# Causal mask of a forgetting attention: added to the broadcast forget sums by GpSimd instead of by mask matmuls

**Profiler page.** One profiled execution on the slowest core, in us unless ns is written; L12 is line 12 of the kernel. 1 busy time (PEld: TensorE's weight loads), 2 busy tenths in 40 slices (PEclk: granted clock), 3 DMA queues, 4 the chain that ended last, 5 costly groups with the idle time before them and its releaser, 6 DMA issues. The chain is left out here.

```text
span 2213.5 us, 24090 instructions
## 1 busy us (share of the span) xinstructions
PE 2079.5 (94%) x9916; PEld 1687.0 (76%) x9916; DVE 995.9 (45%) x1360; ACT 680.0 (31%) x917; POOL 353.4 (16%) x279
## 2 busy tenths in 40 slices
PE   4999899999989999899999989998887999999988
PEld 3888788888867877678888877886554788888877
DVE  5656744554463454542222254234665332232343
ACT  2222222122233444232222224343333232223242
POOL 2202410001142010330001031010211110001120
PEclk8999799999999999999999987997887999999999
DMA  8554355655322321122233212220000233232230
GB/s 317 191 197 166 118 184 179 209 202 176 110 82 76 106 95 49 57 77 93 84 122 94 72 60 83 80 84 1 1 1 24 92 118 92 86 114 88 73 106 38
DMA packets 181195, 232.17 MB, mean 105 GB/s; under 512 B 5396, under 2 KB 162830, under 8 KB 181086
## 3 DMA queue, kind: packets, MB, share of 16 engines
q1 hardware_dynamic: 179344, 229.56, 31.4%
q10 hardware_dynamic: 1742, 1.08, 0.2%
HBM read 228.49 MB, written 2.13 MB: 104 GB/s over the span
## 5 line engine op out<-in xcount | busy, mean ns | idle before, releaser
L602 PE MATMUL bank<-operand_hi,w_hi 128*128 128x512 f32 x1592 | 630.1, 396 | 13.8 <-issue 7.8
L605 PE MATMUL bank<-operand_hi,w_lo 128*128 128x512 f32 x1592 | 627.6, 394 | 5.6 <-DVE w_lo L1593 5.6
L608 PE MATMUL bank<-operand_lo,w_hi 128*128 128x512 f32 x1592 | 627.6, 394 | 2.5 <-DVE operand_lo L1664 2.1
L1593 DVE TENSOR_TENSOR w_lo<-w_raw,w_hi 128x2048 fp32r<-128x2048 f32 (+2 forms) x170 | 369.4, 2174 | 574.0 <-ACT w_hi L1129 561.8
L1129 ACT ACTIVATE w_hi<-w_raw 128x2048 fp32r<-128x2048 f32 (+2 forms) x170 | 297.6, 1751 | 275.0 <-PE bank L608 167.3
L602 PEld LDWEIGHTS bank<-operand_hi,w_hi 128*128 128x128 f32 x1592 | 303.7, 191 | 78.9 <-issue 14.2
L605 PEld LDWEIGHTS bank<-operand_hi,w_lo 128*128 128x128 f32 x1592 | 303.8, 191 | 70.7 <-DVE w_lo L1593 7.6
L608 PEld LDWEIGHTS bank<-operand_lo,w_hi 128*128 128x128 f32 x1592 | 303.2, 190 | 71.2 <-DVE operand_lo L1664 5.4
L2261 POOL TENSOR_TENSOR hidden_lo<-scratch,hidden_hi 128x512 fp32r<-128x512 f32 x80 | 102.2, 1299 | 1018.4 <-DVE scratch L1751 809.7
L605 PE MATMUL bank<-hidden_hi,w_lo 128*128 128x512 f32 x656 | 255.9, 390 | 4.7 <-DVE w_lo L1593 4.7
L602 PE MATMUL bank<-hidden_hi,w_hi 128*128 128x512 f32 x656 | 257.6, 393 | 1.0 <-ACT w_hi L1129 1.0
(11 more groups left out here) (332 smaller groups left out, 2143.8 us busy)
## 6 DMA issues: line engine op xcount, KB each, us to landing
mod_raw<-in_w_ada_dram SPq DMA_DIRECT2D x42, 1024.0 KB, 5.6
w_raw<-in_ffn_w_gate_dram SPq DMA_DIRECT2D x22, 1024.0 KB, 5.3
w_raw<-in_ffn_w_up_dram SPq DMA_DIRECT2D x22, 1024.0 KB, 5.3
w_raw<-in_conv_w_in_dram SPq DMA_DIRECT2D x12, 1024.0 KB, 5.3
w_raw<-in_ffn_w_down_dram SPq DMA_DIRECT2D x16, 768.0 KB, 4.4
w_raw<-in_w_in_dram SPq DMA_DIRECT2D x12, 1024.0 KB, 5.4
w_raw<-in_w_gate_dram SPq DMA_DIRECT2D x11, 1024.0 KB, 5.3
w_raw<-in_w_up_dram SPq DMA_DIRECT2D x11, 1024.0 KB, 5.3
```

Source lines behind the costliest of these rows:

```text
L602: e.matmul(bank, wh[:, k, c], hi[k], start=first, stop=False)
L605: e.matmul(bank, wl[:, k, c], hi[k], start=False, stop=False)
L608: ins = e.matmul(bank, wh[:, k, c], lo[k], start=False, stop=stop and last)
L1593: e.tensor_tensor(w_lo[i % 2][:, 0:n], w_raw[i % 3][:, 0:n], w_hi[i % 2][:, 0:n].bitcast(F32), ALU.subtract).then_inc(*mark(lo_cut, "lo", i))
```

**Starting point.**

| what | value |
|---|---|
| time, median of 3 runs | 2216.82 us (2215.77 to 2216.9) |
| the profiled execution: time, span | 2215.31 us, 2213.5 us |
| PE busy over the span | 2079.5 us, 94% |
| DVE, ACT, POOL busy over the span | 995.9 us (45%), 680.0 us (31%), 353.4 us (16%) |
| 750 to 770 us: PE busy, POOL busy, granted clock | 20.00 us, 2.04 us, 1.00 |
| 770 to 790 us: PE busy, POOL busy, granted clock | 19.18 us, 2.03 us, 1.00 |
| 790 to 810 us: PE busy, POOL busy, granted clock | 20.00 us, 2.03 us, 1.00 |
| 810 to 830 us: PE busy, POOL busy, granted clock | 17.41 us, 2.03 us, 0.91 |
| waits of PE on DVE probabilities, 725 to 895 us | 4.0 us in 3, the longest 2.5 us |
| POOL tensor_tensor 128x512 (L2261), mean of 80 | 1299 ns |

**Reference program.**

```python
def forgetting_attention(h, w_q, k, v, log_fcum, w_o):
    q = (h @ w_q).reshape(bsz, s, N_HEADS, HEAD_DIM).transpose(0, 2, 1, 3) * (HEAD_DIM ** -0.5)
    for i in range(s // Q_BLOCK):                      # 4 blocks of 128 queries
        q0 = i * Q_BLOCK; kend = q0 + Q_BLOCK
        qb, kb, vb = q[:, :, q0:kend], k[:, :, :kend], v[:, :, :kend]
        logits = jnp.einsum("bhqd,bhkd->bhqk", qb, kb)
        logits = logits + log_fcum[:, :, q0:kend, None] - log_fcum[:, :, None, :kend]
        logits = jnp.where(kpos[None, :] <= qpos[:, None], logits, -jnp.inf)
        p = jax.nn.softmax(logits, axis=-1)
        outs.append(jnp.einsum("bhqk,bhkd->bhqd", p, vb))
    return concatenate(outs) @ w_o
```

**Change tried.** The mask matmuls of the scores are gone, and with them the table of pair masks, its load and its conversion. A head's forget sums are laid out in DRAM as a run of ten blocks of 128 (block row i has i + 1 blocks, so 1 + 2 + 3 + 4), written by four stores in place of one, and the broadcast load of a head carries 1280 columns in place of 512. POOL adds the mask to the four diagonal blocks of each head's run, two instructions of 128x256 a head, for pair p + 1 ahead of its divisions of pair p. DVE waits for the masked run in place of the loaded one. Probabilities and their transposes are packed into fewer columns, and ACT moves those of x = 2 by two instructions in place of one.

```diff
-        forget_sums = nc.dram_tensor("forget_sums", (FOX_HEADS, S), F32, kind="Internal").ap()
+        forget_sums = nc.dram_tensor("forget_sums", (FOX_HEADS, FOX_RUN), F32, kind="Internal").ap()
...
             def load_forget(p):
                 for s in due(seen, ("forget_stored",), ("fox_max", p - 2, 2) if p >= 2 else ("mods", len(SEGS) - 1)):
                     e.wait_ge(*s)
                 for hh in range(2):
-                    e.dma_start(fox_fb(p, hh), forget_sums[2 * p + hh:2 * p + hh + 1, :].to_broadcast((P, S))).then_inc(
+                    e.dma_start(fox_fb(p, hh), forget_sums[2 * p + hh:2 * p + hh + 1, :].to_broadcast((P, FOX_RUN))).then_inc(
...
-                    e.dma_start(forget_sums, minus_f[R, :]).then_inc(*mark(forget_stored, "forget_stored"))
+                    for n in range(TT):
+                        e.dma_start(forget_sums[:, fox_at(n):fox_at(n + 1)], minus_f[R, 0:(n + 1) * P]).then_inc(
+                            *mark(forget_stored, "forget_stored"))
...
-                        e.matmul(score_bank[hh][:, start:start + n], Q[p][r, i * P:(i + 1) * P], K[p][r, 0:n], start=start == 0, stop=False,
-                                 skip_group_check=True)
-                    start += n
-                start = 0
-                for i in FOX_TILES[x]:
-                    n = (i + 1) * P
-                    for half in range(2):
-                        for hh in range(2):
-                            r = slice(FOX_DIM * hh, FOX_DIM * hh + FOX_DIM)
-                            for s in due(seen, ("pair_masks",)):
-                                e.wait_ge(*s)
-                            ins = e.matmul(score_bank[hh][:, start + i * P:start + n], pair_r[r, half * P:(half + 1) * P],
-                                           pair_r[r, (2 + half) * P:(3 + half) * P], start=False, stop=half == 1, skip_group_check=True)
+                        ins = e.matmul(score_bank[hh][:, start:start + n], Q[p][r, i * P:(i + 1) * P], K[p][r, 0:n], start=start == 0,
+                                       stop=True, skip_group_check=True)
                     start += n
...
-                        for s in due(seen, ("score", p, x), ("forget", p), ("fox_turned", p - 1, x, 1) if p else ("pair_masks",)):
-                            e.wait_ge(*s)
-                        e.tensor_tensor_reduce(fox_probs(hh, i), score_bank[hh][:, start:start + n], fox_fb(p, hh)[:, 0:n], -1.0, 3.0e38,
+                        for s in due(seen, ("score", p, x), ("masked", p, hh, 1), ("fox_turned", p - 1, x, 1) if p else None):
+                            e.wait_ge(*s)
+                        e.tensor_tensor_reduce(fox_probs(hh, i), score_bank[hh][:, start:start + n], fox_run(fb_start(p, hh), i), -1.0, 3.0e38,
...
+            def fox_mask(p):
+                for hh in range(2):
+                    blocks = fox_fb(p, hh).rearrange("p (b c) -> p b c", c=P)
+                    for n, last in enumerate((blocks[:, 0:3:2, :], blocks[:, 5:10:4, :])):
+                        for s in due(seen, ("forget", p)):
+                            e.wait_ge(*s)
+                        e.tensor_tensor(last, last, cst[:, C_MASK:C_MASK + P].unsqueeze(1).to_broadcast((P, 2, P)), ALU.add).then_inc(
+                            *mark(pool_state, "masked", p, hh, n))
+
+            fox_mask(0)
             for p in range(FOX_PAIRS):
+                if p + 1 < FOX_PAIRS:
+                    fox_mask(p + 1)
                 for x, i in ((1, 0), (2, 1)):
                     pr = fox_probs(1, i)
                     for s in due(seen, ("fox_rs", p, x), ("fox_exp", p, x)):
                         e.wait_ge(*s)
                     e.tensor_scalar(pr, pr, fox_rs(x, 1, i), None, ALU.mult).then_inc(*mark(pool_state, "prob", p, 1, i))
```

More of the change, by code:

```diff
@@ L23 @@
 FOX_HEADS, FOX_DIM = 16, 64
+FOX_RUN = 10 * P
 MLA_HEADS, NOPE, ROPE = 4, 128, 64
@@ L36 @@
 C_COLS = 1217
-PAIR_COLS = 4 * P
 def constant_table():
@@ L57, in constant_table @@
     t[h:ROPE, C_FREQ] = f
[L58 to L64, removed]
+    return t
 class Signal:
@@ L139, in program @@
         pos_landed, p_landed, wf_landed = (signal(n, 16) for n in ("pos_landed", "p_landed", "wf_landed"))
-        pair_landed, forget_stored = signal("pair_landed", 16), signal("forget_stored", 16)
+        forget_stored = signal("forget_stored", 16)
         forget_landed = [signal(f"forget_landed{i}", 16) for i in range(2)]
@@ L187, in program @@
         fgate_lo = at("forget_w_lo", DT * P, F32R, off + 18 * S * 4)[0]
-        pair_r = at("pair_masks", PAIR_COLS, F32R, off + 21 * S * 4)[0]
         cst = at("constants", C_COLS, F32)[0]
@@ L355, in program, with fox_run, fox_probt, probt_tile @@
         O_hi, O_lo = G_hi[0:8], G_lo[0:8]
[L356 to L360, removed]
+        FOX_FB, FOX_PT = 2 * FOX_RUN, 6 * FOX_RUN
+        PT_STEP, PT_COLS = 3 * P, 13 * P
+        fox_at = lambda i: i * (i + 1) // 2 * P
+        def fox_run(start, i):
+            return e_home[:, start + fox_at(i):start + fox_at(i + 1)]
+        fox_probs = lambda hh, i: fox_run(hh * FOX_RUN, i)
+        fb_start = lambda p, hh: FOX_FB + (2 * (p % 2) + hh) * FOX_RUN
+        fox_fb = lambda p, hh: e_home[:, fb_start(p, hh):fb_start(p, hh) + FOX_RUN]
+        def fox_probt(hh, j):
+            start = FOX_PT + hh * PT_COLS + j * PT_STEP
+            return e_home[:, start + j * P:start + S]
+        def probt_tile(hh, i):
+            start = FOX_PT + hh * PT_COLS + i * P
+            if i == 0:
+                return e_home[:, start:start + P].unsqueeze(1)
+            return e_home[:, start:start + (i + 1) * PT_STEP].rearrange("p (j c) -> p j c", c=PT_STEP)[:, :, 0:P]
+        minus_f = E[20]
         score_bank, turn_bank = B[2:4], B[4:6]
@@ L781, in fox_values @@
                             e.wait_ge(*s)
-                        ins = e.matmul(value_bank(p)[r, j * P:S], v_nat[j][:, h * FOX_DIM:(h + 1) * FOX_DIM], fox_probt(hh)[j][:, j * P:S],
+                        ins = e.matmul(value_bank(p)[r, j * P:S], v_nat[j][:, h * FOX_DIM:(h + 1) * FOX_DIM], fox_probt(hh, j),
                                        start=j == 0, stop=j == TT - 1, skip_group_check=True)
@@ L1249, in scalar_program @@
             e.dma_start(wf_home[:, :, 0:FOX_HEADS], t["w_f"].rearrange("(k p) n -> p k n", p=P)).then_inc(*mark(wf_landed, "wf"))
-            for s in due(seen, ("mods", len(SEGS) - 1)):
-                e.wait_ge(*s)
-            e.dma_start(pair_raw[:, 0:PAIR_COLS], t["constants"][:, C_COLS:C_COLS + PAIR_COLS]).then_inc(*mark(pair_landed, "pair_raw"))
             for j, i in enumerate(where["fox_q"]):
@@ L1272, in scalar_program @@
             e.activation(fe[R, :], fe[R, :], ACT.Ln).then_inc(*mark(act_curve, "f_ln"))
-            for s in due(seen, ("pair_raw",), ("fgate",)):
-                e.wait_ge(*s)
-            e.activation(pair_r[:, :], pair_raw[:, 0:PAIR_COLS], ACT.Copy).then_inc(*mark(act_operand, "pair_masks"))
             def fox_key(j, b):
@@ L1305, in fox_move @@
                     e.wait_ge(*s)
[L1306 to L1314, removed]
+                c = 0
+                for i, hh in ((1, 0), (1, 1)) if x == 2 else ((i, 0) for i in FOX_TILES[x]):
+                    ins = e.activation(probt_tile(hh, i), turn_bank[0][:, c:c + (i + 1) * P].rearrange("p (j q) -> p j q", j=i + 1), ACT.Copy)
+                    c += (i + 1) * P
                 ins.then_inc(*mark(act_moved, "fox_pt", p, x, 0))
@@ L1877, in fox_move @@
                             e.wait_ge(*s)
-                        ins = e.tensor_copy(probt_view(1)[:, 0:i + 1, i * P:(i + 1) * P],
+                        ins = e.tensor_copy(probt_tile(1, i),
                                             turn_bank[1][:, c:c + (i + 1) * P].rearrange("p (j q) -> p j q", j=i + 1))
```

**Outcome.** Run time went up by 0.82%.

The changed kernel takes 2232.22 us (median of 4 runs) beside 2216.86 us for the kernel before on the same chip. The ratio is 1.0082, 95% interval 1.0064 to 1.0099: it is slower, by about 15 us in the medians. (Ratios go by executions in the chip's usual, fast state; of the ten of the first experiment's kernel one, at 4125.03 us, is left out.) The profiled execution has a span of 2228.7 us beside 2213.5 us.

The account below looks back on a forecast made before the run. The prediction took PE to bound the attention. Removed mask matmuls (-13 us), stalls (+11.5 us) and a slower clock (+3.6 us) summed to about +2 us: 2219 us, range 2208 to 2229.

Parts of the forecast that it names:

- -13 us for the mask matmuls: Attention, PE: removing the 128 mask matmuls saves about 14 us, of which about 1 us only lengthens existing DVE waits.
- +11.5 us for stalls: Attention, PE: about 5 and 6 us waiting for POOL's late divisions of pairs 1 and 2, about 0.5 us in pair 0.
- +3.6 us for a slower clock: After the two longer stalls the granted clock falls, costing 3.6 us; about 1.8 us was lost after an earlier 2.5 us wait.
- about 14 us of PE time go: Attention, PE: the mask matmuls' 10.7 us of weight loads and 4.3 us of issue gaps before them mostly vanish.
- the 1 us: Attention, PE: about 1 us of the time removed only lengthens waits for DVE that are there already.
- +2.1: Whole sum of -13, +11.5 and +3.6 us, given in the prediction as about +2 us.
- the stalls at 5 and 6 us: Pairs 1 and 2: divisions start some 6 and 7 us late against about 1 us of slack, stalling PE about 5 and 6.
- 7 to 7.5: Broadcast loads of pairs 2 and 3: with 640 KB a head they land after 7 to 7.5 us, against 5.4 with 256 KB.
- 3.3: POOL, before the divisions: four masks at 0.65 to 1.08 us each take about 3.3 us.
- about 0.5 us: Pair 0: its longer store, load and mask add about 0.5 us.
- Pairs 3 to 7: Attention, later pairs: their loads are in time, so no stall is counted for them.
- One reading of the prediction: Attention, profile before: PE is the limit, busy for 20.00 of 20 us in most stretches, waiting for DVE only 4.0 us.

Follow-up runs that it names:

- the first experiment: The changed kernel, but for pairs 1 and 2 POOL divides for the pair first and masks the next pair after it: 2214.65 us, ratio 0.9999 to before.

**Why the prediction was right about the mechanism and wrong about the sum.**

The prediction was 2219 us, in a range of 2208 to 2229 us, as -13 us for the mask matmuls, +11.5 us for stalls and +3.6 us for a slower clock. The kernel took 2232.22 us, 15.4 us more than before in the medians.

**The main cause of the loss.** POOL runs its instructions in order, and the change put the masks of the next pair of heads in front of the divisions of the present one. The loads of pairs 2 and 3 are issued too late for that, so POOL waits for a transfer that the present pair does not need, and PE waits 5.82 and 6.47 us for the divisions of pairs 1 and 2. With the lower clock behind them, the two stalls are 16.00 us. With the divisions put first in these two pairs, the kernel took 0.9999 times the time before (0.9986 to 1.0012), and PE's wait on POOL fell from 12.6 to 0.3 us. With POOL's order kept and the two loads issued earlier, it took 0.9985 times (0.9971 to 0.9999). Either repair takes back the whole loss, with the same bytes, layout and masks, so the cause is order and lateness together. What remains after a repair, the masks' own price and that of the larger loads in pair 0, is about as much as the mask matmuls were worth, and the repaired kernel is as fast as the kernel before.

The lengths of the attention put a price on each part. A length is one profiled execution; pair 0 is counted from the first scores to its value product, the others from one value product to the next, in us:

| kernel | attention | pair 0 | pairs 1, 2 | pairs 3 to 7 |
|---|---|---|---|---|
| the kernel before | 160.44 | 20.18 | 38.33 | 101.93 |
| its mask matmuls left out | 156.03 | 19.67 | 37.26 | 99.10 |
| the change without POOL's masks (larger loads, four stores, packed layout) | 155.48 | 20.73 | 37.26 | 97.49 |
| with POOL's masks, loads of pairs 2 and 3 issued early | 160.48 | 24.27 | 37.25 | 98.95 |
| the change as it is | 176.19 | 23.88 | 53.26 | 99.05 |

So the mask matmuls were worth 4.41 us, the larger loads and stores cost 1.06 us in pair 0, the masks 3.54 us more there, and the two late loads 16.00 us in pairs 1 and 2. The 1.5 us by which pairs 3 to 7 are shorter without POOL's masks are the clock behind one wait in pair 4, which fell in the other four executions and not in that one (below).

**The step that failed: "about 14 us of PE time go".** The prediction added the 10.7 us of weight-load time of the 128 mask matmuls and 4.3 us of gaps in front of them, and took 1 us off for longer waits: 13 us. Leaving them out shortened the attention by 4.41 us, while the waits of PE in it grew from 4.8 to 5.9 us: the 1 us was right, and the 14 us were some 5.5 us. This is 8.6 us of the 13.7 us that the sum missed in the attention (15.75 us beside +2.1). The traces show where the time was not. The rows before, around the scores and masks of one x = 1 group (query blocks 2 and 0; timeline; PEld is the weight load):

```profile
794.71 1.14 PE L744 MATMUL bank<-hidden_scratch 64*128 64x384 f32 x8
...
795.57 0.53 PEld L755 LDWEIGHTS bank<-pair_masks 64*128 64x128 f32 x8
795.60 0.64 PE L755 MATMUL bank<-pair_masks 64*128 64x128 f32 x8
796.18 0.19 PEld L798 LDWEIGHTS bank<-w_hi,operand_hi 128*128 128x128 f32 x1
```

and the same place after:

```profile
814.84 1.14 PE L759 MATMUL bank<-hidden_scratch 64*128 64x384 f32 x8
...
815.90 0.19 PEld L802 LDWEIGHTS bank<-w_hi,operand_hi 128*128 128x128 f32 x1
```

From the scores to the next product it is 1.47 us before and 1.06 us after: eight mask matmuls with 0.53 us of weight loads and 0.64 us of matmul time were worth 0.41 us. The gaps did not go with the masks either. An x = 0 group before (the weight loads of pair 0):

```profile
732.31 0.30 PEld L744 LDWEIGHTS bank<-hidden_scratch 64*128 64x128 f32 x4
732.85 0.19 PEld L755 LDWEIGHTS bank<-pair_masks 64*128 64x128 f32 x2 [0.24 <-issue]
733.28 0.19 PEld L755 LDWEIGHTS bank<-pair_masks 64*128 64x128 f32 x2 [0.23 <-issue]
733.54 0.19 PEld L806 LDWEIGHTS bank<-operand_hi,w_hi 128*128 128x128 f32 x1
```

and after:

```profile
733.81 0.30 PEld L759 LDWEIGHTS bank<-hidden_scratch 64*128 64x128 f32 x4
734.87 0.19 PEld L810 LDWEIGHTS bank<-operand_hi,w_hi 128*128 128x128 f32 x1 [0.76 <-issue]
```

The scores and the masks took 1.23 us and the scores alone 1.06 us: the next product starts only 0.17 us sooner, and the gap in front of it is 0.76 us. Here the masks lay for the most part in time that passes behind the scores in any case; why the next product starts no sooner is not shown. The masks used 64 rows of the array each, in pairs on its two halves. The Trainium skill ("TensorE: Matmul & The Clock Gate", section "The mechanism" of Part 3) says that matmuls in different row groups overlap, weight loads included; the trace agrees, with eight weight loads of 0.19 us each within 0.53 us.

**Pairs 1 and 2: right mechanism, stalls sized a little low.** The prediction put the stalls at 5 and 6 us and the slower clock behind them at 1.8 us each, 14.6 us in all. PE waited 5.82 and 6.47 us, 12.3 us, and the clock cost the other 3.7 of the 16.00 us of the table. The windows behind the two stalls (us, then busy us and instructions of PE, PEld, DVE, ACT and POOL, granted clock, DMA share, GB/s):

```profile
776.30:780.00 3.70, 3.70 (x12) 1.97 (x12) 1.18 (x4) 0.38 (x1) 1.08 (x1) 0.50 0.00 0
804.00:807.30 3.30, 3.30 (x8) 1.39 (x8) 1.18 (x4) 0.00 (x0) 1.92 (x3) 0.50 0.00 0
```

PE works there at the lower of its two levels, 1.2 in place of 2.4 GHz: the scores at 777.94 us took 2.08 us in place of 1.13. The load of pair 2 took 8.3 us where 7 to 7.5 were estimated; issued with no weight load right in front of it, it took 4.7 us. Four masks took 2.8 us where 3.3 were estimated.

**Pair 0: "about 0.5 us" was too small.** The prediction gave no working for it; the larger load and stores cost 1.06 us and the masks 3.54 us more, in the changed kernel itself 4.2 us in all (23.88 beside 19.67 us). Two masks and the rest of the load come ahead of DVE's row extreme, which started 3.29 us behind the first scores (737.10 us) in place of 1.34 us (733.65 us); then ACT's exponentials, a weight conversion of ACT and one of DVE follow in program order, and the division comes too late for PE's transposes: a wait of 2.85 us, where the kernel before had none. The prediction counted no clock here, and behind this wait it fell too. The windows behind that wait in pair 0, and behind the wait in pair 4, with POOL's masks and early loads:

```profile
743.50:746.80 3.30, 3.30 (x10) 1.76 (x8) 2.30 (x11) 2.03 (x9) 0.94 (x1) 0.50 0.79 272
825.40:828.70 3.30, 3.20 (x12) 2.30 (x12) 2.11 (x9) 1.63 (x6) 0.73 (x2) 0.50 0.97 311
```

and without the masks:

```profile
743.60:747.00 3.40, 3.39 (x19) 2.48 (x20) 2.43 (x11) 2.56 (x9) 0.00 (x0) 1.00 0.78 268
824.80:828.20 3.40, 3.28 (x16) 1.86 (x17) 2.69 (x11) 1.63 (x6) 0.98 (x2) 1.00 0.81 267
```

Of the 3.54 us, 1.9 us are longer waits (2.92 and 0.27 us in place of 1.26 us), and the other 1.6 us are left to the clock. In pair 4 the wait is 2.65 us in both, so there the clock alone makes the difference (22.48 beside 21.04 us), and it is not the masks' doing.

**Pairs 3 to 7: right.** Their loads were in time, and they gained 2.88 us, as with the mask matmuls alone left out (2.83 us).

One reading of the prediction was loose and bears on nothing here: PE was busy for 20.00 of 20 us in two of the four stretches shown, not in most.

**What to carry to other kernels.**

Work moved onto an idle engine is not free when that engine also serves the critical path: look at what each new instruction waits for, and at what stands behind it in program order. A prefetch-like step belongs behind the work of the present stage, or its transfer must be issued early enough. Price small matmuls by the time from the product before them to the product after them, not by their busy time or by gaps next to them. Before two stage lengths of single executions are compared, look at the granted clock behind each wait.

**What the runs showed that was not expected.**

A 64-row matmul of 128 columns with its own weight load was worth about 34 ns in this stage (4.41 us by 128), where the profile gives each a mean of 345 ns. A broadcast load of two runs of 640 KB landed after 4.7 us when the weight load before it had long been issued, less than two of 256 KB took right behind a weight load (5.4 us) and much less than two of 640 KB there (8.3 us): the place weighed more than the 2.5 times larger size. And the same wait of PE, 2.65 us in pair 4, was followed by a granted clock of 0.50 in one execution and of 1.00 in another, which was worth about 1.5 us.
